# Recurrence merges on stacked heads: two block-diagonal products per merge step in place of four single-head ones

### What is the reference?

```python
def chunk_gated_delta(q, k, v, g, beta, s0):
    ...
    a_low = jnp.where(strict, jnp.einsum('bhnid,bhnjd->bhnij', k_beta, k) * decay, 0.0)
    lmat = a_low + jnp.eye(CHUNK, dtype=f32)
    rhs = jnp.concatenate([v_beta, k_beta * jnp.exp(gcum)[..., None]], axis=-1)
    sol = lax.linalg.triangular_solve(lmat, rhs, left_side=True, lower=True, unit_diagonal=True)
    ...
    def step(S, inp):
        u_n, w_n, qd_n, att_n, kt_n, gt_n = inp
        v_new = u_n - jnp.einsum('bhck,bhkv->bhcv', w_n, S)
        o_n = jnp.einsum('bhck,bhkv->bhcv', qd_n, S) + jnp.einsum('bhij,bhjv->bhiv', att_n, v_new)
        S = S * gt_n[..., None, None] + jnp.einsum('bhck,bhcv->bhkv', kt_n, v_new)
        return S, o_n
```

### What was edited?

The off-diagonal blocks and inverse blocks of four heads (for 64 rows: of two heads) are laid on the 128 rows as a block-diagonal matrix, so each merge product is two matmuls of 128 rows instead of four. For that `inputs` loads more pieces: T5, B5 and V5 first (18 transfers), then T6, B6, V6 and W5 (14), where before there were 11. VectorE turns the early part of the 32-row merge with its transpose, ScalarE copies the late part (`fill_late`), and the signs move into the ScalarE copies. W5, the full inverse, is held in two sets of tiles per direction, by the parity of the step. GpSimd clears more tiles at the start.

```diff
-        Wd, Td, B5 = ([m.sb(f"{x}{d}", [P, HEADS, P]) for d in DIRS] for x in ("w_diagonal", "t_diagonal", "a_off32_"))
-        B6 = [m.sb(f"a_off64_{d}", [P, HEADS, HALF]) for d in DIRS]
+        T5, T6 = ([m.sb(f"{x}{d}", [P, 2, 2, n]) for d in DIRS] for x, n in (("t_first", BLK), ("t_early", HALF)))
+        B5, V5, B6, V6 = ([m.sb(f"{x}{d}", [P, 2, 2, P]) for d in DIRS] for x in ("a_off32_", "w_second", "a_off64_", "w_late"))
+        W5 = [[m.sb(f"w_full{d}{i}", [P, HEADS, P]) for i in range(2)] for d in DIRS]
         k_, v_, att = ([m.sb(f"{x}{d}", [P, HEADS, P]) for d in DIRS] for x in ("k_tile", "v_tile", "att_tile"))
         S = m.sb("state", [P, 4, Q, P])
-        P5s = [m.sb(f"product32_{i}", [P, Q, P]) for i in range(2)]
-        T6, P6s = ([m.sb(f"{x}{i}", [P, Q, HALF]) for i in range(2)] for x in ("t_early", "product64_"))
-        W5, new4 = [m.sb(f"w_full{c}", [P, Q, P]) for c in range(4)], m.sb("new", [P, 4, Q, P])
+        WIN = P + HALF
+        P5s, P6s = ([m.sb(f"{x}{i}", [P, 2 * WIN]) for i in range(2)] for x in ("product32_", "product64_"))
+        new4 = m.sb("new", [P, 4, Q, P])
...
-        merge_bank = lambda y: (bank[4], bank[5]) if y in (1, 3) else (bank[6], bank[7])
+        merge_bank = lambda y, i: bank[(4 if y in (1, 3) else 6) + i][:, :, :].rearrange("p a b -> p (a b)")
+        X2, X26 = slice(0, P), slice(0, 2 * P)
+        within = lambda b: slice(b % 2 * BLK, b % 2 * BLK + BLK)
+        stacked = lambda s, b: slice(s * HALF + b % 2 * BLK, s * HALF + b % 2 * BLK + BLK)
...
-        IN_DMAS = 2 * BLOCKS + 3
+        FIRST_DMAS, LATE_DMAS = 2 * (1 + 2 * Q), 2 * 5 + BLOCKS
...
                         y = (g - 1) * 4 + d * 2 + 1
-                        sp.wait_ge(w5, y + 1)
-                        sp.wait_ge(p6, y + 1)
-                    for dst, src in ((Td[d], T_dram[u][d]), (Wd[d], W_dram[u][d])):
-                        for b in range(BLOCKS):
-                            p0 = (b * nt + t - t0) * HEADS
-                            sp.dma_start(dst[span(b), :, span(b)], src[p0:p0 + HEADS].rearrange("h (j i) -> j h i", j=BLK)).then_inc(in_loaded[d], 16)
-                    for a, b in OFF[d]:
-                        sp.dma_start(B5[d][span(a), :, span(b)], A_dram[d][span(a), t, :, span(b)]).then_inc(in_loaded[d], 16)
-                    sp.dma_start(B6[d][EARLY[d]], A_dram[d][EARLY[d], t, :, LATE[d]]).then_inc(in_loaded[d], 16)
+                        sp.wait_ge(x2, y + 1)
+                    row = lambda b: slice((b * nt + t - t0) * HEADS, (b * nt + t - t0 + 1) * HEADS)
+                    by_group = lambda src: src.rearrange("(q h) (j i) -> j q h i", q=2, j=BLK)
+                    by_two = lambda src: src.rearrange("(q r s) (j i) -> j q r s i", q=2, r=2, j=BLK)
+                    for p, (a, b) in enumerate(OFF[d]):
+                        sp.dma_start(T5[d][:, :, p], T_dram[u][d][row(a)].rearrange("(q h) (j i) -> (h j) q i", q=2, j=BLK)).then_inc(first_loaded[d], 16)
+                        off = A_dram[d][span(a), t, :, span(b)].rearrange("j (q h) i -> j q h i", q=2)
+                        for h in range(Q):
+                            sp.dma_start(B5[d][span(h), :, p, span(h)], off[:, :, h]).then_inc(first_loaded[d], 16)
+                            sp.dma_start(V5[d][span(h), :, p, span(h)], by_group(W_dram[u][d][row(b)])[:, :, h]).then_inc(first_loaded[d], 16)
+                    if g > 0:
+                        sp.wait_ge(x26, y + 1)
+                    if g > 1:
+                        sp.wait_ge(solved, (g - 2) * 4 + d * 2 + 2)
+                    off = A_dram[d][EARLY[d], t, :, LATE[d]].rearrange("j (q r s) i -> j q r s i", q=2, r=2)
+                    for s in range(2):
+                        for b in early_pair(d):
+                            sp.dma_start(T6[d][stacked(s, b), :, :, within(b)], by_two(T_dram[u][d][row(b)])[:, :, :, s]).then_inc(late_loaded[d], 16)
+                        half = slice(s * HALF, (s + 1) * HALF)
+                        sp.dma_start(B6[d][half, :, :, half], off[:, :, :, s]).then_inc(late_loaded[d], 16)
+                        for b in late_pair(d):
+                            sp.dma_start(V6[d][stacked(s, b), :, :, stacked(s, b)], by_two(W_dram[u][d][row(b)])[:, :, :, s]).then_inc(late_loaded[d], 16)
+                    for b in range(BLOCKS):
+                        sp.dma_start(W5[d][g % 2][span(b), :, span(b)], W_dram[u][d][row(b)].rearrange("h (j i) -> j h i", j=BLK)).then_inc(late_loaded[d], 16)
...
                 def product32(y):
                     g, c, d, t = at_of(y)
-                    pe.wait_ge(in_loaded[d], 16 * IN_DMAS * (g + 1))
+                    pe.wait_ge(first_loaded[d], 16 * FIRST_DMAS * (g + 1))
                     if y == 1:
                         pe.wait_ge(decays, len(PIECES))
-                    elif y:
-                        pe.wait_ge(w_ready, y if y >= 4 else y - 1)
-                    for h in range(Q):
-                        last = mm(merge_bank(y)[0][:, h], B5[d][:, HEAD[c].start + h], Td[d][:, HEAD[c].start + h], start=True, stop=True)
+                    for p in range(2):
+                        last = mm(merge_bank(y, 0)[:, p * BLK:(p + 1) * BLK], B5[d][:, c % 2, p], T5[d][:, c % 2, p], start=True, stop=True)
                     last.then_inc(p5, 1)
 
                 def merge32(y):
                     g, c, d, t = at_of(y)
-                    h0, er = HEAD[c].start, EARLY[d]
-                    flat = merge_bank(y)[0][er].rearrange("p a b -> p (a b)")
                     pe.wait_ge(e5, y + 1)
-                    for h in range(Q):
-                        last = mm(flat[:, h * HALF:(h + 1) * HALF], Wd[d][er, h0 + h, er], P5s[y % 2][er, h, er], start=True, stop=True)
-                    last.then_inc(x1, 1)
-                    for h in range(Q):
-                        last = mm(merge_bank(y)[1][:, h], P5s[y % 2][:, h], Wd[d][:, h0 + h], start=True, stop=True)
+                    if y >= 2:
+                        pe.wait_ge(w_ready, y if y >= 4 else y - 1)
+                    for p in range(2):
+                        at = p * WIN + HALF - OFF[d][p][0] * BLK
+                        last = mm(merge_bank(y, 1)[:, X2], P5s[y % 2][:, at:at + P], V5[d][:, c % 2, p], start=(p == 0), stop=(p == 1))
                     last.then_inc(x2, 1)
 
                 def product64(y):
                     g, c, d, t = at_of(y)
-                    h0, er, lr = HEAD[c].start, EARLY[d], LATE[d]
-                    flat = merge_bank(y)[0][lr].rearrange("p a b -> p (a b)")
+                    pe.wait_ge(late_loaded[d], 16 * LATE_DMAS * (g + 1))
                     pe.wait_ge(t6, y + 1)
-                    for h in range(Q):
-                        last = mm(flat[:, h * HALF:(h + 1) * HALF], B6[d][er, h0 + h], T6[y % 2][er, h], start=True, stop=True)
+                    for r in range(2):
+                        last = mm(merge_bank(y, 0)[:, r * HALF:(r + 1) * HALF], B6[d][:, c % 2, r], T6[d][:, c % 2, r], start=True, stop=True)
                     last.then_inc(p6, 1)
 
                 def merge64(y):
                     g, c, d, t = at_of(y)
-                    er, lr = EARLY[d], LATE[d]
-                    flat = merge_bank(y)[0][er].rearrange("p a b -> p (a b)")
                     pe.wait_ge(e6, y + 1)
                     pe.wait_ge(w5, y + 1)
-                    for h in range(Q):
-                        last = mm(flat[:, (Q + h) * HALF:(Q + h + 1) * HALF], P6s[y % 2][lr, h], W5[c][lr, h, lr], start=True, stop=True)
+                    pe.wait_ge(v6, y + 1)
+                    for r in range(2):
+                        at = r * WIN + HALF - EARLY[d].start
+                        last = mm(merge_bank(y, 1)[:, X26][:, r * P:(r + 1) * P], P6s[y % 2][:, at:at + P], V6[d][:, c % 2, r], start=True, stop=True)
                     last.then_inc(x26, 1)
...
+                    pe.wait_ge(w5, x + 1)
+                    pe.wait_ge(v6, x + 1)
                     pe.wait_ge(w_ready, x + 1)
                     for h in range(Q):
-                        last = mm(psC[c][:, h], W5[c][:, h], v_[d][:, HEAD[c].start + h], start=True, stop=True)
+                        last = mm(psC[c][:, h], W5[d][g % 2][:, HEAD[c].start + h], v_[d][:, HEAD[c].start + h], start=True, stop=True)
...
                 def keep32(y):
                     act.wait_ge(p5, y + 1)
-                    nc.scalar.activation(P5s[y % 2][:, :, :], merge_bank(y)[0][:, :, :], ACT.Copy).then_inc(e5, 1)
+                    nc.scalar.activation(P5s[y % 2].rearrange("p (a n) -> p a n", a=2)[:, :, HALF:HALF + BLK],
+                                         merge_bank(y, 0)[:, 0:2 * BLK].rearrange("p (a n) -> p a n", a=2), ACT.Copy, scale=-1.0).then_inc(e5, 1)
+
+                def fill_late(y):
+                    g, c, d, t = at_of(y)
+                    a, b = late_pair(d)
+                    x = merge_bank(y, 1)[span(a), X2]
+                    act.wait_ge(x2, y + 1)
```

(60 more changed lines are left out.)

### What did one profiled run look like?

One profiled execution on the slowest core, in us unless ns is written; L12 is line 12 of the kernel. 1 busy time (PEld: TensorE's weight loads), 2 busy tenths in 40 slices (PEclk: granted clock), 3 DMA queues, 4 the chain that ended last, 5 costly groups with the idle time before them and its releaser, 6 DMA issues. The chain is left out here.

```text
span 2386.3 us, 31464 instructions
## 1 busy us (share of the span) xinstructions
PE 2222.3 (93%) x12076; PEld 1481.3 (62%) x12076; DVE 1028.9 (43%) x1846; ACT 627.1 (26%) x1306; POOL 238.1 (10%) x287
## 2 busy tenths in 40 slices
PE   5999999899887999999999999998999989999999
PEld 3888678689874444343434343433677778787777
DVE  3789536646663121212011111111865674665555
ACT  4443324343431111010101010100443441333431
POOL 5323345600020000000000000000000000000000
PEclk9999999899997999999999999999999999999999
DMA  6125666554447999999999999999322114322131
GB/s 242 54 60 169 208 230 213 159 155 124 148 159 320 426 427 426 427 427 428 427 427 428 427 428 427 428 427 383 126 89 71 36 31 182 130 89 71 54 142 53
DMA packets 198768, 577.37 MB, mean 242 GB/s; under 512 B 66968, under 2 KB 101761, under 8 KB 148609
## 3 DMA queue, kind: packets, MB, share of 16 engines
q1 hardware_dynamic: 190488, 562.61, 60.7%
q0 software_dynamic: 2496, 8.40, 1.1%
q10 hardware_dynamic: 5673, 4.83, 0.6%
HBM read 543.29 MB, written 32.51 MB: 241 GB/s over the span
## 5 line engine op out<-in xcount | busy, mean ns | idle before, releaser
L1861 PE MATMUL ps_gate_up<-expert_ring,pair_columns 128*64 128x512 f32 x1024 | 456.2, 598 | 43.4 <-DMA expert_ring<-in_moe_w_up_dram 36.1
L1862 PE MATMUL ps_gate_up<-expert_ring,pair_columns 128*64 128x512 f32 x1024 | 457.2, 599 | 0.0
L1861 PEld LDWEIGHTS ps_gate_up<-expert_ring,pair_columns 128*64 128x64 f32 x1024 | 135.9, 138 | 324.3 <-issue 321.9
L120 PE MATMUL second_bank<-stream_high,columns_high 128*128 128x512 f32 x640 | 260.1, 406 | 9.4 <-PEq L92 5.4
L2173 DVE TENSOR_TENSOR hidden_tokens<-silu_gate,ps_gate_up 64x512 f32<-64x512 f32 x64 | 42.3, 690 | 492.0 <-ACT silu_gate L2051 491.5
L122 PE MATMUL second_bank<-stream_high,columns_low 128*128 128x512 f32 x640 | 251.7, 393 | 0.0
L121 PE MATMUL second_bank<-stream_low,columns_high 128*128 128x512 f32 x640 | 251.2, 393 | 0.0
L1848 PE MATMUL ps_down<-expert_ring,hidden_columns 128*64 128x512 f32 x512 | 226.8, 595 | 0.1
L1849 PE MATMUL ps_down<-expert_ring,hidden_columns 128*64 128x512 f32 x512 | 226.8, 595 | 0.0
L1848 PEld LDWEIGHTS ps_down<-expert_ring,hidden_columns 128*64 128x64 f32 x512 | 67.4, 137 | 130.4 <-issue 125.3
L120 PEld LDWEIGHTS second_bank<-stream_high,columns_high 128*128 128x128 f32 x640 | 121.4, 190 | 40.0 <-issue 13.8
(11 more groups left out here) (534 smaller groups left out, 3794.3 us busy)
## 6 DMA issues: line engine op xcount, KB each, us to landing
expert_ring<-in_moe_w_gate_dram SPq DMA_DIRECT2D x128, 1024.0 KB, 25.5
expert_ring<-in_moe_w_up_dram SPq DMA_DIRECT2D x128, 1024.0 KB, 26.2
expert_ring<-in_moe_w_down_dram SPq DMA_DIRECT2D x128, 1024.0 KB, 25.7
win_ring<-in_gdn_w_in_dram SPq DMA_DIRECT2D x16, 1024.0 KB, 7.6
late_mod_ring<-in_w_mod_dram SPq DMA_DIRECT2D x16, 1024.0 KB, 5.8
stream_raw<-in_w_in_even_dram SPq DMA_DIRECT2D x16, 1024.0 KB, 5.6
stream_raw<-in_w_in_odd_dram SPq DMA_DIRECT2D x16, 1024.0 KB, 5.1
stream_raw<-in_w_ple_gate_dram SPq DMA_DIRECT2D x8, 1024.0 KB, 10.9
```

The source lines that it names most:

```text
L120: nc.tensor.matmul(out, sh, mh, start=start, stop=False)
L1861: mm(psA[LO, c], xe[:, e, k], ex.gate_up[s0][:, j, cols], start=(k == 0), stop=(k == KC - 1))
L1862: last = mm(psA[HI, c], xe[:, e, k], ex.gate_up[s1][:, j, cols], start=(k == 0), stop=(k == KC - 1))
```

### How long did it take before?

| what | value |
|---|---|
| time, median of three executions (lowest, highest) | 2388.25 us (2386.64, 2392.12) |
| span of the profiled execution | 2386.3 us |
| TensorE busy | 2222.3 us, 93% of the span |
| VectorE busy | 1028.9 us, 43% |
| ScalarE busy | 627.1 us, 26% |
| GpSimd busy | 238.1 us, 10% |
| packets of SyncE's queue (q1) | 190488 |

### What was expected?

TensorE set the pace before; SyncE's queue was expected to set a 33 to 34 us period afterwards. A start costing 20 to 25 us against a small later gain made about 18 us in sum: 2406 us, range 2374 to 2432.

### Did it help?

Slower: a run takes 1.9% more time than it did.

The changed kernel takes 2435.4 us (median of 4) against 2390.2 us of the kernel before in the same comparison: ratio 1.0188, 95% interval 1.0175 to 1.0200, so 45 us slower.

The account below looks back on a forecast made before the run.

Parts of the forecast that it names:

- The rivals: In the follow-up runs: the added transfers' packets, or the new copy chain between products, hold the changed kernel; no chance given.
- that start costs 20 to 25 us, against a small gain later: Before the second step: four longer input calls and two scatters leave TensorE idle, costing 20 to 25 us.
- the sum: Over the recurrence: start loss of 20 to 25 us against a small later gain, about 18 us slower.
- this term: Start of the recurrence: four calls before the second step, each 10 us longer, costing 20 to 25 us.
- The later steps: Steps after the start: SyncE sets a period of 33 to 34 us against 34.6, a small gain.
- The place of k in the queue: SyncE's queue: next step's k stands behind later inputs, so keys land late and scale_k, k_new and update wait; unsized.
- The other side: SyncE's queue: small transfers issue in about 0.33 us, call 11, period 29, kernel about 2370 us; faster given 0.25.
- a single small row: SyncE's queue before the change: such a transfer right behind another still costs 0.43 us.

### Why the direction was right and the size wrong

**Main cause.** The kernel became 45.2 us slower because each call that loads the blocks of a merge issues 32 transfers instead of 11 on one queue, nearly all at 0.43 to 0.60 us each, and this queue then sets the pace of the recurrence: in a full step it issued without a gap for 37.2 us, where a step had taken 34.6 us before. With the issues of a call cut to 14, at the same bytes, 2% fewer packets and the same count and shapes of products, the time fell from 2435.4 to 2367.6 us; with the old kernel's transfers split from 11 to 32 a call and nothing else changed, it rose from 2391.0 to 2442.2 us. The rivals fall with these two runs: neither the packets nor the new chain of copies accounts for the loss.

**What held.** The forecast was slower, by about 18 us, through SyncE's issues. What a merge holds TensorE for was also judged well: 1.6 us was estimated, with five blocks of products, and the kernel's four blocks took 1.8 us, against 3.6 before.

**The step that failed: "that start costs 20 to 25 us, against a small gain later".** The start was counted only up to the second step, and there the estimate holds: the fifth call of `inputs` begins at 508.9 us instead of 487.2, 21.7 us later, and TensorE begins the last k_new products of the first step 17.2 us later (504.3 for 487.1). But the queue goes on setting the pace beyond it, and the second step, for which the sum had no loss, lost another 20 us: its last k_new products begin 37.1 us later (555.5 for 518.3). These are the last k_new products of the first and the second step, before and after:

```profile
487.10 1.06 PE L1177 MATMUL gdn_bank<-new,k_tile 128*128 128x128 f32 x8
518.33 1.06 PE L1177 MATMUL gdn_bank<-new,k_tile 128*128 128x128 f32 x8
```

```profile
504.33 1.14 PE L1200 MATMUL gdn_bank<-new,k_tile 128*128 128x128 f32 x8
555.45 1.14 PE L1200 MATMUL gdn_bank<-new,k_tile 128*128 128x128 f32 x8
```

Before the change the sixth and seventh calls also followed close on one another, so that a longer call pushed all that came behind it: the sixth begins 32.8 us later (533.3 for 500.5), the seventh 41.4 us later (550.1 for 508.7) and the eighth 45.3 us later (568.9 for 523.6). The first issues of the fifth, sixth and seventh call, before and after:

```profile
487.22 2.33 SPq L1008 DMA_DIRECT2D t_diagonal<-t_blocks  x4
500.48 1.80 SPq L1008 DMA_DIRECT2D t_diagonal<-t_blocks  x4
508.73 1.80 SPq L1008 DMA_DIRECT2D t_diagonal<-t_blocks  x4
```

```profile
508.93 0.37 SPq L1019 DMA_DIRECT2D t_first<-t_blocks  x1
533.29 0.37 SPq L1019 DMA_DIRECT2D t_first<-t_blocks  x1
550.11 0.43 SPq L1019 DMA_DIRECT2D t_first<-t_blocks  x1
```

Counted to the eighth call, this term is 45 us, and it was put at half.

**The later steps gave nothing back.** For the full steps that follow, a period of 33 to 34 us was forecast, just under the 34.6 us of before; it was 37.2 us. The sum had 32 issues at 0.47 us, 15 us a call; a call took 16.7 to 17.5 us, because some transfers take longer (0.58 us for those of 64 KB, 0.60 us for some of 16 KB) and because a single issue now and then took about a microsecond more (four issues in 2.73 us where 1.91 is usual); v, k and attention took 2.9 us where the sum had 2.5. Two more full steps added 4.9 us, and the last step, which has no call behind it, gave 5.5 us back: 45.3 + 4.9 - 5.5 is, to rounding, the 44.8 us by which the last matmul of the recurrence came later.

**The place of k in the queue was not the cause.** It was said that keys standing behind the next inputs arrive late and hold the step. They did arrive late (24 us of waits), but with k of direction 0 moved ahead of the inputs, after which these waits were gone, the kernel still took 2432.9 us. The last blocks of the call then held the step instead; the queue was as full as before.

**The other side.** The forecast had the kernel faster if small transfers issue in about 0.33 us; they took 0.43 us, followed by 0.04 us, as long as transfers of four times the bytes in the kernel before. The transfer of "a single small row" from which 0.43 us was read is one row spread over 128 partitions, 64 KB in all; for 8 KB the same figure came out. With 14 issues a call, where the queue has slack, the new products are worth 4 us a step (30.6 against 34.6 us) and not the 7 us that TensorE saves. ScalarE and VectorE were forecast to stay off the path; there TensorE waited for their copies (once for 1.6 us on ScalarE), at a mean granted clock of 0.94.

**What stays open.** The run with 14 issues fills the tiles with other blocks, so it shows the price of the issues and is no version to use; whether the block-diagonal layout can be loaded in so few transfers was not tried. Why a single issue now and then takes a microsecond more is not known.

### What carries over to other kernels?

Count the issues of a queue as one would the busy time of an engine: transfers per step times the interval between neighbours in the trace, and compare it with the step, the start included, before splitting transfers to suit a wider product. To size a longer start, follow the queue call by call until it would wait for an engine again; here the delay did not end with the second step's first blocks but grew from 21.7 us at the fifth call to 45.3 at the eighth. When a queue is full, moving an issue forward can merely move the wait to another tile, as it did here.

### What did the runs show of the hardware?

An issue right behind another costs nearly the same whatever it moves: 0.43 us for 8 KB in 64 runs of 128 bytes, 0.45 us for 32 KB in 256, 0.58 us for 64 KB, and 0.43 to 0.45 us for the 512 KB of v or k. Where the queue had stood before it, an issue took 0.32 to 0.39 us. Each issue put 16 packets on the queue beside those of its data: 252 issues more at the same bytes were 4032 packets more. The Trainium skill's page "DMA: Bandwidth & Descriptors", section "Issuing engines are not separate DMA queues", says that issuing on several engines saves only the time in which the sequencer initiates the DMA, and calls that time usually small beside the DMA itself. Beside one DMA that is so here (0.43 us of 1.7 to 1.9 us to landing), but 64 of them a step made the queue the slowest part of the stage while the DMA engines were busy for 0.45 of it.

With TensorE waiting for the queue, the granted clock of the stretch from 425 to 569 us was 0.70 on average, between its two levels (1.2 and 2.4 GHz, 0.50 and 1.00 in the rows), with TensorE busy for 81 of 144 us; in the kernel before it was 0.95 over the same 144 us, with TensorE busy for 131:

```profile
425.00:569.00 144.00, 131.45 (x1100) 114.39 (x1099) 77.95 (x185) 60.48 (x173) 32.67 (x55) 0.95 0.54 147
```

What that alone cost was not measured apart.
